# A two-block transformer kernel: other distances between the steps of the stick-breaking attention

## The diff under test

`spread` used to lay the steps evenly over the places. It now takes a distance behind each step, and scales the distances to the 120 places. Behind steps 1 and 2 of a 512-column unit and behind the three steps of the unit after it (all but the very first) the distance is 1.7, behind the others 1.0. These five are the distances between z of the 512-column unit and its rest. The places of the eight `turn` steps and of the HGRN2 steps go through the same new rounding: a step that stood behind a triple may stand one triple earlier. No instruction is added or removed.

```
-def spread(units, first, last):
+def spread(units, first, last, distance=None):
...
+    steps = [(unit, n) for unit in units for n in range(STEPS_OF[unit[0]])]
+    after = [distance(*step) if distance else 1 for step in steps]
+    total, places, before = sum(after), 8 * (last - first), 0
+    for (unit, n), far in zip(steps, after):
+        place = next(p for p in range(places) if total * (p + 1) > before * places + total - 1e-9)
+        before += far
+        STEPS_AT[first + place // 8][place % 8] += 1
+        if n == 0:
+            SIDE[first + place // 8].append(unit)
+def chain_distance(unit, n):
+    u = unit[1]
+    return 1.7 if (u % T == T - 1 and n > 0) or (u % T == 0 and u > 0) else 1.0
...
-spread([("sb", n) for n in range(SB_UNITS + SB_AFTER)], 4, 19)
+spread([("sb", n) for n in range(SB_UNITS + SB_AFTER)], 4, 19, chain_distance)
```

## The program it belongs to

```
proj = xn @ w_in                 # 1024 -> 11 column groups of 512
q, k, v of stick-breaking; q, f, i, g of HGRN2; two gates
z   = q.k / 8                    # per head, queries in blocks of 128
sp  = where(s < t, softplus(z), 0)
rest = reversed cumsum(sp) - sp
w   = where(s < t, exp(log_sigmoid(z) - rest), 0)
o   = w @ v
```

## The kernel as it stood

| | |
|---|---|
| time, median of three | 2103.98 us |
| the profiled execution | 2102.69 us, its span 2100.9 us |
| PE busy | 2056.8 us (98%) |
| DVE / ACT / POOL busy | 54% / 44% / 28% |
| stretch of the change, 1345 to 1490 us | PE busy 138.19 of 145 us, DVE 97.90 |

### Profiler output for the unedited kernel

The page is one execution under the profiler, slowest core; times in us unless marked ns, Lnnn a source line. Parts: engine busy times, 40 slices in busy tenths (PEclk is TensorE's granted clock), DMA queues, the critical chain, the costliest instruction groups (busy, mean ns, idle before and its releaser), DMA issues.

```text
span 2100.9 us, 31378 instructions
## 1 busy us (share of the span) xinstructions
PE 2056.8 (98%) x12462; PEld 1791.5 (85%) x12462; DVE 1142.4 (54%) x1776; ACT 918.0 (44%) x1564; POOL 597.9 (28%) x438
## 2 busy tenths in 40 slices
PE   7999999999999999999999999999999999999999
PEld 6876789999887876789999887877788889999987
DVE  6417458776305117458776305477576445877700
ACT  4227454446324127454445325445434434445611
POOL 3531130001544431130001543444466431000252
PEclk9999999999999999999999999999999999999999
DMA  5320023232323320023232331311211322333232
GB/s 194 101 90 22 1 91 116 90 117 92 119 91 100 91 80 21 1 91 115 89 118 91 118 93 51 89 52 51 61 51 51 105 97 81 101 101 114 84 114 71
DMA packets 129147, 178.85 MB, mean 85 GB/s; under 512 B 10163, under 2 KB 78062, under 8 KB 129006
## 3 DMA queue, kind: packets, MB, share of 16 engines
q1 hardware_dynamic: 128414, 175.24, 26.5%
q10 hardware_dynamic: 592, 1.64, 0.2%
HBM read 174.76 MB, written 2.10 MB: 84 GB/s over the span
## 4 chain that ended last, share of the span: by engine, by line
PE 42%; issue 42%; POOL 7%; DVE 6%; ACT 2%; DMA 0%; POOLq 0%; DVEq 0%; ACTq 0%
PE PS L1797 10%; PE PS L1799 10%; PE PS L1798 10%; POOL w_lo L651 7%; PE PS L2153 2%; PE PS L2116 2%; PE PS L2273 1%; PE PS L2092 1%; DVE nmax L1405 1%; PE PS L2249 1%; PE PS L2241 1%; PE PS L1851 1%; PE PS L2123 1%; PE PS L2059 0%; PE PS L1803 0%
## 5 line engine op out<-in xcount | busy, mean ns | idle before, releaser
L651 POOL TENSOR_TENSOR w_lo<-R,w_hi 128x1024 fp32r<-128x1024 f32 x168 | 404.2, 2416 | 1197.8 <-ACT w_hi L744 1139.4
L1797 PE MATMUL PS<-w_hi,xt_hi 128*128 128x512 f32 x928 | 374.8, 404 | 11.0 <-DVE R L1606 4.4
L1797 PE MATMUL PS<-xt_hi,w_hi 128*128 128x256 f32 (+1 forms) x1216 | 366.9, 302 | 0.0
L1799 PE MATMUL PS<-w_hi,xt_lo 128*128 128x512 f32 x928 | 363.2, 391 | 0.0
L1798 PE MATMUL PS<-w_lo,xt_hi 128*128 128x512 f32 x928 | 362.5, 391 | 0.0
L1799 PE MATMUL PS<-xt_hi,w_lo 128*128 128x256 f32 (+1 forms) x1216 | 361.4, 297 | 0.0
L1798 PE MATMUL PS<-xt_lo,w_hi 128*128 128x256 f32 (+1 forms) x1216 | 361.2, 297 | 0.0
L744 ACT ACTIVATE w_hi<-R 128x1024 fp32r<-128x1024 f32 (+1 forms) x180 | 182.9, 1029 | 391.3 <-PE PS L1799 391.1
L1797 PEld LDWEIGHTS PS<-xt_hi,w_hi 128*128 128x128 f32 x1216 | 232.8, 191 | 7.0 <-issue 1.0
L1798 PEld LDWEIGHTS PS<-xt_lo,w_hi 128*128 128x128 f32 x1216 | 232.8, 191 | 7.0 <-issue 1.0
L1799 PEld LDWEIGHTS PS<-xt_hi,w_lo 128*128 128x128 f32 x1216 | 232.7, 191 | 6.6
(11 more groups left out here) (301 smaller groups left out, 3542.0 us busy)
## 6 DMA issues: line engine op xcount, KB each, us to landing
R<-in_w_in SPq DMA_DIRECT2D x56, 512.0 KB, 3.7
R<-in_w_down SPq DMA_DIRECT2D x40, 512.0 KB, 3.4
UW<-in_w_gate SPq DMA_DIRECT2D x36, 512.0 KB, 3.9
UW<-in_w_up SPq DMA_DIRECT2D x36, 512.0 KB, 5.0
raw<-in_w_in SPq DMA_DIRECT2D x36, 512.0 KB, 3.6
R<-in_w_out SPq DMA_DIRECT2D x24, 512.0 KB, 3.3
R<-in_w_ffn_down SPq DMA_DIRECT2D x20, 512.0 KB, 3.4
UW<-in_w_ffn_gate SPq DMA_DIRECT2D x18, 512.0 KB, 4.0
```

What stands on the lines that cost most here:

```text
L651: nc.gpsimd.tensor_tensor(w_lo[:, r, 0:subs, :], raw_of(stage, lap)[:, r, 0:subs, :], w_hi[:, r, 0:subs, :].bitcast(F32), ALU.subtract).th ...
L1797: mm(out_, a_hi, b_hi, start=start, stop=False, **kw)
L1799: return mm(out_, a_lo, b_hi, start=False, stop=stop, **kw)
```

## On the chip

The kernel needs nearly the same time, 0.17% more.

The changed kernel takes 2107.28 us (median of 20 runs, 2105.56 to 2108.11), the kernel before 2103.8 us (20 runs, 2102.24 to 2104.95). The ratio is 1.0017, with a 95% interval of 1.0011 to 1.0024: slower by 3.5 us, inside the range, 2.8 us above the forecast. The span of the profiled execution is 2105.9 us against 2100.9. The spans differ by more than the medians because of which execution was profiled: that of the kernel before (2102.69 us) stands 1.1 us under the median of its 20 runs, that of the changed kernel (2107.67 us) 0.4 above its own.

A forecast was written before the change was run, and what follows sets the result against it. PE, busy 98% of the span, was taken as the bound. Exchange -0.9 and clock +1.4 gave +0.5 us on the profiled 2102.69, so 2103.2; adding 1.29 for the median gave 2104.5 us, range 2100.6 to 2107.8.

The forecast's parts named there:

- The old waits go: PE's waits on DVE line 1622 ahead of 512-column rests, plus a copy wait: 7.4 of 8.1 us removed, 0.7 left.
- The copies are late: PE waits for DVE's late copies of slots 11, 15 and 7: 3.4, 2.2 and 0.9 us, together 6.5.
- The exchange: In the stage, old waits removed (-7.4 us) against new copy waits (+6.5): -0.9 us, between -2.8 and +0.9.
- The clock falls: PE's clock drops to half speed behind the new long wait at slot 12: +1.4 us, bounds 0 and 1.7.
- Behind the stage: Two PE waits of 2.0 us behind the stage hang on a copy at unchanged places: left as they were.
- The rival of hidden copies: Copy waits on PE cost under 3 us and the gain stands: some 2098 us; chance 0.10.
- The rival of more than one new fall: PE's clock falls at slots 8, 12 and 16, three falls costing 5.1 us: 2109.1 us; chance 0.09.
- The signs that I named: PE's waits: line 1626 from 6.3 to under 1.5 us, 1610 from 4.4 to about 10, with 3 at unit 19.

The follow-up runs named there:

- one copy put back: Changed kernel with the fourth copy of slot 11 made ahead of the softplus of unit 19 on DVE again: 2100.43 us.
- the harm alone: Kernel before with only the fourth copy of slot 11 moved behind the softplus of unit 19: 2110.08 us.
- e5_copies_placed: Changed kernel with copies of slots 11 and 15 a place early, those of slot 7 placed by hand, old rounding for turn and HGRN2 steps: 2097.35 us.
- e2_copies_first: Changed kernel with all twelve copies of slots 7, 11 and 15 one place earlier in DVE's order: 2098.98 us.
- the last three experiments: e5_copies_placed (2097.35 us); kernel before with the new HGRN2 rounding alone (2104.17); e5_copies_placed with distance 1.35 for 1.7 (2099.55).

## Afterwards

### Why the prediction was right, and where it was short

**The old waits go.** Right. Predicted: 0.7 us of them stay, at unit 7 and where POOL is beside the softplus. Measured: 0.98 and 0.39 us idle at units 7 and 23, 1.7 us of delay. The place at unit 7 was right, the size was not: seven triples arrived 6.8 us after z, but I had priced that chain with the copy (7.0) or with POOL (7.3), and it met both: the rest began 7.9 us after z.

**The copies are late.** Right in all three slots. Taken 3.4, 2.2 and 0.9 us of delay; measured 3.9, 2.3 (0.28, 0.10 and 1.39 us idle) and 0.9. At slot 12 the upper end of 3.9 applied, with POOL's line 639 beside both contended lines.

**The exchange.** Predicted -0.9 us, between -2.8 and +0.9. By the idle times of PE with 0.17 each, the delays of the stage went from 8.3 to 8.8: +0.5. Inside the bounds, but the sign is the other one: I took the exchange for a small gain, and it is a small loss, because 1.0 us more of the old waits stayed and the copies cost 0.6 more.

**The clock falls.** Right that it does, and the step that was mis-sized is its price: I took 1.4 us and bounded it by 1.7, from the only fall in the trace. At slot 12 it was low from 1430.0 to 1436.8; with 0.7 us of that idle the loss is 6.1 / 2 = 3.0 us. The experiment with one copy put back gives 2.9. My bound was the length of one fall; nothing in the trace said that it could not last twice as long. By the rule of the Trainium skill that I weighed ("TensorE: Matmul & The Clock Gate", Part 1), one idle stretch is enough; the kernel with the harm alone agrees, with its single wait of 4.75 us and a clock of 0.50 behind it. In the changed kernel itself the second low stretch begins near 1505.07, right behind the first of the two waits behind the forget gates (2.04 us idle, ended at 1505.03) and ahead of the second, so it did not take two.

**Behind the stage.** I left this stretch alone, and it got 1.1 us longer. 0.7 is the rounding of the HGRN2 steps, which I told as part of the change and priced at nothing: the first of them meets the forget gates a triple earlier. The other 0.4 is the clock there, 0.51 on average from 1505 to 1512 where it had been 0.50 for 3.4 us only, less a shorter second wait (1.29 us idle for 1.96). This part is of the profiled execution, and need not be in every other.

**The sum.** In the stage 0.5 of waits and 3.0 of clock make 3.5, measured 3.2; behind it 1.1; the medians differ by 3.5 and the executions' spans by 5.0, 0.7 of which stands ahead of the stage. Against the forecast the clock was 1.6 us dearer, the exchange 1.4, the rounding 0.7: 3.7 together, all to the same side. That the median came out only 2.8 above the forecast is in part luck: I added the 1.29 us by which the median of three runs stood over the profiled execution, and in the changed kernel the median lies 0.4 under the profiled one. The rival of hidden copies (2098) was wrong for this kernel, but it is what the kernel gives once the copies are early (2097.35). The rival of more than one new fall did not come: slots 8 and 16 kept the full clock. The signs that I named did: the waits on line 1626 fell to 1.4 us (under 1.5), those on 1610 rose to 9.4 (about 10), with the long one at unit 19 and three more at slot 16, some 40 us later.

### What to carry to other kernels

A table that spreads steps over a bottleneck engine's work sets the order of every engine that walks it: when steps are moved, look on each in-order engine for the short instruction that now stands behind a long chain, since the move is as good as the worst of these. A wait removed in several places at about 1 us each can be spent in one place at 4, and the one is dearer: here TensorE's clock fell behind it, for 2.9 us more. Try the new distances with the short instructions moved ahead of the chains: here that turned a loss of 3.5 us into a gain of 5.0, and of 6.1 with the copies of slot 7 placed by hand and the old rounding kept for the other steps.

### What the runs showed that was not expected

How long the clock stays low does not follow from the wait ahead of it. Behind 3.72 us idle the granted clock was 0.51 for 7 us; behind 4.75 us it was 0.50 for 3.4. Behind the forget gates, with waits of 2.04 and 1.96 us idle in both, the clock was at 0.50 for 3.4 us in the kernel before and for 6.8 in e5_copies_placed. No wait of up to 1.6 us idle, as that of unit 7 in e2_copies_first, was followed by a low clock.

Nor does it follow from the kernel alone. Every timed execution has its mean granted clock on record, and executions of one kernel differ in it: beside the last three experiments the kernel before had 0.999 in 12 runs (2102.09 to 2103.47 us) and 0.998 in 11 (2103.79 to 2104.95), and e5_copies_placed 0.999 in four (2096.80 to 2097.35) and 0.998 in three (2098.00 to 2098.24). 3.4 us more at half clock are 0.0008 of the mean and cost up to 1.7 us, so longer falls in some executions would explain both; only the profiled executions show the falls themselves. There the two lengths go with what PE did behind the fall. In the changed kernel the clock fell near 1430.0, while PE still waited for another 0.7 us, and stayed low for 6.8; in the kernel with the harm alone it fell near 1433.4, 0.5 us after PE had gone on, PE worked all the time, and it came back after 3.4. The other nine falls of the nine profiles line up in the same way, the long ones with the more idle time of PE inside them. No experiment moved the one against the other, so the cause is not shown. One profile thus doesn't give the price of a fall: take its bounds from several.
